# Token sums held in PSUM, the freed SBUF used for weights, and the last expert's second product taken bank by bank

### Which function is being tuned?

```python
h = h + mixer(rmsnorm(h, norm_mix[l]), ...)
h = h + moe(rmsnorm(h, norm_moe[l]), w_router[l], b_router[l], w1[l], b1[l], w2[l], b2[l])
return rmsnorm(h, norm_final)

# moe: each token goes to its 4 best experts by xt @ w_router + b_router, gate = softmax(top_val)
def expert_block(args):
    xb, e = args
    hh = xb @ w1[e] + b1[e]                      # w1[e]: 1024 x 2048
    glu = jnp.minimum(hh[:, 0::2], SWIGLU_LIMIT)
    lin = jnp.clip(hh[:, 1::2], -SWIGLU_LIMIT, SWIGLU_LIMIT)
    act = glu * jax.nn.sigmoid(SWIGLU_ALPHA * glu) * (lin + 1.0)
    return act @ w2[e] + b2[e]                   # w2[e]: 1024 x 1024
# out[token] = sum over its experts of gate * y
```

### What was edited?

`h` loses its own place in SBUF and lies at the start of `arena`; `arena` grows by as much as `h` took. Once the mixer is done, TensorE multiplies `h` by the identity into four PSUM banks (`sums_start`), every `combine` accumulates on top of them, and `add_up` is gone. The place of `h` then takes a chunk of w1 of item 1, so that all four chunks 0 to 3 of that item have places outside the ring, and the order of the loads of items 2 to 4 follows. The other uses of PSUM move to the four banks that are left. In the last item the two last chunks of w1 have a signal each, `combine` of the item before is done ahead of chunk 4, and transposes, copies and second product go in two halves, the first as soon as the first bank's activation is there. The final norm reads the sums from PSUM: ScalarE squares, then VectorE multiplies by the gain, then one engine scales each half of the tokens.

```diff
...
-ARENA = 9984
-WARM = 5
-EARLY = 3
+ARENA = 12032
+EARLY = 4
...
-        h = sb("h", [P, TC, D])
...
+        h = arena[:, 0:TC * D].rearrange("p (c n) -> p c n", c=TC)
+        at = [TC * D]
...
-        w1_early = [w1_extra[:, 0:2 * F], w1_extra[:, 2 * F:4 * F], arena[:, 0:2 * F]]
+        w1_more = arena[:, 0:4 * F]
+        w1_early = [w1_extra[:, 0:2 * F], w1_extra[:, 2 * F:4 * F], w1_more[:, 0:2 * F], w1_more[:, 2 * F:4 * F]]
+        SUM, UP, DOWN, ROWS, LOGIT = (0, 3), 6, 5, 2, (0, 6)
...
+            sp.wait_ge(h_taken, 1)
+            sp.wait_ge(xn2_ready, TC)
+            sp.dma_start(w1_early[2], w1_v[1, :, 1, 0, :]).then_inc(early_in[2], 16)
...
-            sp.wait_ge(w1_used, 6)
-            load_chunk(1, 3, early_in[3])
-            load_chunk(2, 2, w1_in[1])
-            sp.wait_ge(w1_used, KC)
-            load_pair(2, 0)
-            for g in range(2):
-                sp.wait_ge(w2_used, g + 1)
-                sp.dma_start(w2_slots(0, g), w2_half[2, :, g, :]).then_inc(w2_in[0][g], 16)
+            for a in (1, 0):
+                sp.wait_ge(w1_used, KC - 2 * a)
+                load_pair(2, a)
+            load_w2(2, 0)
...
+            sp.wait_ge(w1_used, KC + 6)
...
+            sp.wait_ge(w1_used, KC + 8)
+            sp.dma_start(w1_more, w1_pair[3, :, 1, :]).then_inc(early_in[1], 16)
+            load_w2(3, 1)
+            for a in (2, 3):
...
+            for a in (0, 1):
+                load_pair(4, a)
+            load_w2(4, 0)
...
+            for j in range(2):
+                sp.wait_ge(w1_used, KC * (n - 2) + KC - 1 + j)
+                sp.dma_start(w1_ring[:, KC - 2 + j, :], w1_v[bass.ds(e, 1), :, KC // 2 - 1, j, :].rearrange("e p n -> (e p) n")
+                             ).then_inc(last_up[j], 16)
...
-                link(pool.tensor_tensor(ss[:, c:c + 1], last_ss[:, 2 * c:2 * c + 1], last_ss[:, 2 * c + 1:2 * c + 2],
-                                        ALU.add))
-                inverse_rms(c, rstd3)
+                link(pool.tensor_scalar(ms[:, c:c + 1], last_ss[:, 2 * c:2 * c + 1], last_ss[:, 2 * c + 1:2 * c + 2], EPS,
+                                        ALU.add, ALU.add))
+                pool.tensor_tensor(rstd[:, c:c + 1], ms[:, c:c + 1], neg_half[:, 0:1], ALU.pow).then_inc(rstd3, 1)
...
-                    act.wait_ge(last_added, 2 * c + g + 1)
-                    act.activation(squares[:, c, row_half[g]], h[:, c, row_half[g]], ACT.Square,
+                    act.wait_ge(last_mm, 2 * c + g + 1)
+                    act.activation(squares[:, c, row_half[g]], psum[:, SUM[c] + g, :], ACT.Square, scale=D ** -0.5,
                                    accum_out=last_ss[:, 2 * c + g:2 * c + g + 1]).then_inc(sumsq3, 1)
-            for c in range(TC):
-                act.wait_ge(rstd3, c + 1)
-                act.wait_ge(weighted, c + 1)
-                act.activation(xn[:, c, row_half[1]], xn[:, c, row_half[1]], ACT.Copy, scale=rstd[:, c:c + 1]
-                               ).then_inc(final_act, 1)
+            act.wait_ge(rstd3, 1)
+            act.wait_ge(weighted, 2)
+            act.activation(xn[:, 0, :], xn[:, 0, :], ACT.Copy, scale=rstd[:, 0:1]).then_inc(final_act, 1)
...
-            def add_up(i):
-                for n_done, c in enumerate((1, 0)):
-                    dve.wait_ge(put_mm, TC * i + n_done + 1)
-                    dve.tensor_tensor(h[:, c, :], h[:, c, :],
-                                      psum[:, (6, 1)[c]:(8, 3)[c], :].rearrange("p a n -> p (a n)"),
-                                      ALU.add).then_inc(put_added, 1)
-                dve.wait_ge(put_added, TC * i + TC)
...
-                rows = slice(64 * q, 64 * q + 64)
-                ins = dve.tensor_tensor(act_r.rearrange("s (j p) -> s p j", j=4)[:, rows, :],
-                                        lin[:, cut].rearrange("s (p j) -> s p j", j=4),
-                                        sig[:, cut].rearrange("s (p j) -> s p j", j=4), ALU.mult)
-            ins.then_inc(act_ready, 1)
-            add_up(n - 2)
...
-                    dve.wait_ge(last_mm, 2 * c + g + 1)
-                    dve.tensor_tensor(h[:, c, row_half[g]], h[:, c, row_half[g]], psum[:, (6, 1)[c] + g, :], ALU.add
-                                      ).then_inc(last_added, 1)
-            dve.wait_ge(last_added, 4)
-            for c in range(TC):
-                dve.tensor_tensor(xn[:, c, row_half[1]], h[:, c, row_half[1]], gain_b[:, row_half[1]], ALU.mult
-                                  ).then_inc(weighted, 1)
-            for c in range(TC):
-                dve.wait_ge(rstd3, c + 1)
-                dve.scalar_tensor_tensor(out=xn[:, c, row_half[0]], in0=h[:, c, row_half[0]], scalar=rstd[:, c:c + 1],
-                                         in1=gain_b[:, row_half[0]], op0=ALU.mult, op1=ALU.mult).then_inc(final_dve, 1)
+                    dve.wait_ge(sumsq3, 2 * c + g + 1)
+                    dve.tensor_tensor(xn[:, c, row_half[g]], psum[:, SUM[c] + g, :], gain_b[:, row_half[g]], ALU.mult
+                                      ).then_inc(weighted, 1)
+            dve.wait_ge(weighted, 4)
+            dve.wait_ge(rstd3, 2)
+            dve.tensor_scalar(xn[:, 1, :], xn[:, 1, :], rstd[:, 1:2], None, ALU.mult).then_inc(final_dve, 1)
...
+            def sums_start(c, half):
+                return pe.matmul(psum[:, SUM[c] + half, :], ident[:, :], h[:, c, half * 512:(half + 1) * 512], start=True,
+                                 stop=False)
...
+            pe.wait_ge(top_ready, 1)
+            sums_start(0, 0)
...
-            for _ in range(WARM):
-                pe.matmul(psum[:, 6, 0:KC * E], ident[:, :], wr_sb[:, :, :].rearrange("p k e -> p (k e)"), start=True,
-                          stop=True)
+            sums_start(0, 1)
+            sums_start(1, 0)
...
+            sums_start(1, 1).then_inc(h_taken, 1)
...
-            def combine(i, reuse=True, start=True):
+            def combine(i):
                 pe.wait_ge(y_ready, i + 1)
                 pe.wait_ge(comb_ready, i + 1)
-                for c in (1, 0):
-                    if reuse:
-                        pe.wait_ge(put_added, TC * i - c)
+                for c in range(TC):
                     for g in range(2):
-                        last = pe.matmul(psum[:, (6, 1)[c] + g, :], comb[g * SLOTS:(g + 1) * SLOTS, c, :],
-                                         y_sb[g * SLOTS:(g + 1) * SLOTS, :], start=start, stop=True)
-                    last.then_inc(put_mm, 1)
-            def gated_bias(i):
-                pe.wait_ge(put_added, TC * i)
+                        pe.matmul(psum[:, SUM[c] + g, :], comb[g * SLOTS:(g + 1) * SLOTS, c, :],
+                                  y_sb[g * SLOTS:(g + 1) * SLOTS, :], start=False, stop=False)
...
             gather(1, 1)
+            transpose_act(0)
+            transpose_rows(1)
             pe.wait_ge(gate_ready, 2)
             for c in range(TC):
-                last = pe.transpose(psum[:, 1, c * P:(c + 1) * P], gate_t[:, c, :], ident[:, :])
+                last = pe.transpose(psum[:, UP + 1, T + c * P:T + (c + 1) * P], gate_t[:, c, :], ident[:, :])
             last.then_inc(gateT_mm, 1)
-            transpose_act(0)
-            transpose_rows(1)
             transpose_put(0, 0)
             down(0, 0, 16)
...
+                if k == 4:
+                    combine(n - 2)
+                    transpose_put(n - 1, 1, ROWS)
                 up_chunk(k, w1_ring[:, k, :], False)
-            pe.wait_ge(w1_in[3], 16 * n - 16)
+            pe.wait_ge(last_up[0], 16)
+            up_chunk(KC - 2, w1_ring[:, KC - 2, :], False)
+            pe.wait_ge(last_up[1], 16)
             for q in range(2):
-                for k in (KC - 2, KC - 1):
+                for g in range(2):
+                    last = pe.matmul(psum[g * SLOTS:(g + 1) * SLOTS, UP + q, :], xe[:, KC - 1, :],
+                                     w1_ring[:, KC - 1, g * F + q * 512:g * F + (q + 1) * 512], start=False, stop=True)
+                last.then_inc(bank_done, 1)
...
+            def last_down(t):
+                q = t // 2
+                pe.wait_ge(last_in[t], 16)
+                for j in range(2):
                     for g in range(2):
-                        last = pe.matmul(psum[g * SLOTS:(g + 1) * SLOTS, 3 + q, :], xe[:, k, :],
-                                         w1_ring[:, k, g * F + q * 512:g * F + (q + 1) * 512], start=False,
-                                         stop=k == KC - 1)
-                last.then_inc(bank_done, 1)
-            combine(n - 2)
-            transpose_act(n - 1)
-            transpose_put(n - 1, 1)
+                        last = pe.matmul(psum[g * SLOTS:(g + 1) * SLOTS, DOWN, :],
+                                         actT[:, 2 * q + j, (t % 2) * SLOTS:(t % 2 + 1) * SLOTS],
+                                         w2_ring[:, 1, 2 * t + j, g * 512:(g + 1) * 512], start=t == 0 and j == 0,
+                                         stop=t == 3 and j == 1)
```

(112 more changed lines are left out.)

90 lines of the change are left out of this document (47 added, 43 removed).

### Where does the old version spend its time?

How to read it: one execution, slowest core, us unless ns; L and a number is a source line. 1 busy time by engine, 2 the same in 40 slices (tenths; PEclk the granted TensorE clock), 3 DMA queues, 4 the chain that set the end, 5 groups by cost and what they waited for, 6 DMA issues and landing times.

```text
span 1091.4 us, 12351 instructions
## 1 busy us (share of the span) xinstructions
PE 1013.0 (93%) x4859; PEld 421.6 (39%) x4859; DVE 311.1 (29%) x615; ACT 154.8 (14%) x281; POOL 44.2 (4%) x102
## 2 busy tenths in 40 slices
PE   6999999999999999999999999999999999989986
PEld 5888754333333333233333333333333333323332
DVE  3775424222222222111222222222222222111223
ACT  4522231111110111000111111111111011100112
POOL 6131100000000000000000000000000000000000
PEclk9999999999999999999999999999999999998998
DMA  9943577999999999999999999999999999999993
GB/s 286 360 130 116 193 273 296 412 414 425 428 428 428 429 428 428 429 428 429 427 429 428 428 430 426 430 428 428 429 428 430 428 428 429 428 428 427 427 424 165
DMA packets 48729, 422.52 MB, mean 387 GB/s; under 512 B 10050, under 2 KB 21314, under 8 KB 23010
## 3 DMA queue, kind: packets, MB, share of 16 engines
q1 hardware_dynamic: 44848, 421.57, 93.1%
q10 hardware_dynamic: 3858, 0.63, 0.4%
HBM read 421.14 MB, written 1.05 MB: 387 GB/s over the span
## 4 chain that ended last, share of the span: by engine, by line
DMA 49%; PE 46%; DVE 2%; ACT 1%; issue 1%; ACTq 0%; POOL 0%; SPq 0%; DVEq 0%; POOLq 0%
DMA w_ring<-in_w_dram 49%; PE psum L1522 21%; PE psum L1543 7%; PE psum L1279 5%; PE psum L1401 3%; PE psum L1565 2%; PE psum L1489 1%; PE psum L1301 1%; PE psum L1504 1%; PE psum L1264 1%; PE psum L1323 1%; PE psum L1497 0%; PE psum L1574 0%; PE psum L1516 0%; PE psum L1480 0%
## 5 line engine op out<-in xcount | busy, mean ns | idle before, releaser
L1522 PE MATMUL psum<-w_ring,arena 128*64 128x512 f32 x1992 | 447.8, 597 | 53.0 <-DMA w_ring<-in_w_dram 52.0
L1522 PEld LDWEIGHTS psum<-w_ring,arena 128*64 128x64 f32 x1992 | 138.5, 137 | 343.4 <-issue 231.5
L1543 PE MATMUL psum<-w_ring,arena 128*64 128x512 f32 x1024 | 226.8, 595 | 2.4 <-ACT arena L739 0.5
L1113 DVE TENSOR_SCALAR arena<-psum 128x512 f32<-128x512 f32 x31 | 21.5, 692 | 640.8 <-PE psum L1522 640.8
L1543 PEld LDWEIGHTS psum<-w_ring,arena 128*64 128x64 f32 x1024 | 71.5, 137 | 137.0 <-issue 131.4
L748 ACT ACTIVATE arena<-arena 128x512 f32<-128x512 f32 x31 | 19.6, 631 | 509.8 <-DVE arena L1113 509.8
L1130 DVE TENSOR_TENSOR h<-h,psum 128x1024 f32<-128x1024 f32 x62 | 72.5, 1209 | 5.5 <-PE psum L1565 5.5
L1565 PE MATMUL psum<-arena 64*128 64x512 f32 x248 | 63.4, 631 | 0.0
L1489 PE MATMUL psum<-xn,arena 128*64 128x512 f32 x248 | 58.5, 592 | 0.0
L1279 PE MATMUL psum<-arena,w_ring 128*128 128x256 f32 x224 | 50.3, 382 | 0.0
L752 ACT ACTIVATE arena<-psum 128x512 f32<-128x512 f32 x32 | 19.1, 597 | 216.6 <-PE psum L1543 216.6
(11 more groups left out here) (266 smaller groups left out, 581.6 us busy)
## 6 DMA issues: line engine op xcount, KB each, us to landing
w_ring<-in_w_dram SPq DMA_DIRECT2D x182, 2048.0 KB, 24.2
w_ring<-in_w_dram SPq DMA_DIRECT2D x15, 1024.0 KB, 6.7
w_ring<-in_w_in_dram SPq DMA_DIRECT2D x11, 1024.0 KB, 13.4
w_ring<-in_w_out_dram SPq DMA_DIRECT2D x4, 1024.0 KB, 9.6
arena<-in_w_dram SPq DMA_DIRECT2D x2, 2048.0 KB, 12.5
h<-in_x_dram SPq DMA_DIRECT2D x2, 512.0 KB, 4.7
arena<-in_w_dram SPq DMA_DIRECT2D x1, 1024.0 KB, 7.3
out_dram<-xn SPq DMA_DIRECT2D x2, 512.0 KB, 2.6
```

What stands on the lines that cost most here:

```text
L1113: dve.tensor_scalar(glu, pairs[:, :, 0], LIMIT, None, ALU.min).then_inc(glu_ready, 1)
L1522: last = pe.matmul(psum[g * SLOTS:(g + 1) * SLOTS, 3 + q, :], xe[:, k, :], w[:, g * F + q * 512:g * F + (q + 1) * 512], start=False, stop= ...
L1543: last = pe.matmul(psum[g * SLOTS:(g + 1) * SLOTS, 5, :], actT[:, k % 4, (k // 4) * SLOTS:(k // 4 + 1) * SLOTS], w2_ring[:, b, k, g * 512: ...
```

### How fast was the old version?

| what | us |
|---|---|
| median of three executions | 1090.17 |
| the profiled execution, its own time | 1093.08 |
| its span in the profile | 1091.4 |
| TensorE busy (93% of the span) | 1013.0 |
| VectorE busy (29%) | 311.1 |
| ScalarE busy (14%) | 154.8 |
| DMA in the chain that ended last | 49% |
| TensorE in it | 46% |

### What happened to the run time?

The kernel needs nearly the same time, 0.19% less.

The kernel after takes 1088.26 us (median of 20 executions, 1086.15 to 1090.34), the kernel before in the same rounds 1090.38 us (1088.92 to 1092.13). The ratio is 0.9981, interval 0.9975 to 0.9988: 2.1 us faster, where 5.7 us were forecast.

A forecast was written before the change was run, and what follows sets the result against it. The weights were taken to bound the kernel from about 200 us to the last item, with the DMA full at 428 GB/s. Gains of 1.8 + 2.8 + 1.1 = 5.7 us gave 1084.5 us, range 1082.0 to 1087.8.

The forecast's parts named there:

- the head: Before about 200 us: 1 MB of weights loaded ahead, 2.45 us, less 0.6 us of added TensorE work; net gain 1.8 us.
- the end: Last item, behind the last w1 chunk: one chunk of products left instead of two, second product begins earlier; gain 2.8 us.
- the clock: TensorE's clock may fall in a wait, allowed for in a 2.8 us gain; falling in the last product costs 7 us.
- The long middle: From about 200 us to the last item: weights bound, so taking add-ups off VectorE and waits off combines gains nothing.
- the way to a slower kernel: Longer TensorE chain before item 0 and PSUM bank conflicts delay early loads, half clock in last product: 1093 us; slower 0.03.
- The norm: Final norm: ScalarE squares from PSUM without the addition before it, one addition less on GpSimd; gain 1.1 us.

### Why was the prediction wrong?

The forecast was 1084.5 us, 5.7 us less than before, and 1088.26 us was measured, 2.1 us less, outside the range of 1082.0 to 1087.8. The direction was right, the gain under half of the forecast.

The main cause: a gain of about 2 us at the head is what is left, because the end of the kernel gained nothing. In the last item the put-back of the item before (`combine` and its transposes) stands behind the wait for the third pair of w1 in program order, though it needs none of it. TensorE idled 2.5 us, and only then did the put-back, 2.3 us of work at full clock that would have fitted into the idle time; in this trace it did most of it at half clock. Moving these lines ahead of the wait, and nothing else, gave 1084.43 us, 6.3 us less than the kernel before in the same rounds and 3.8 us less than the kernel after by the medians. With the order kept and the idle time filled with products that nobody reads, the kernel took 1086.14 us. By the traces the loss of 3.9 us is 2.3 us of order and 1.6 us of clock; in two traces of variants in which the clock stayed up by itself it is the 2.3 us alone.

Point by point:

- The long middle, bound by the weights, was said to give nothing for VectorE's additions to h and their waits. Right: VectorE's busy time fell from 311.1 to 241.2 us, and the DMA still moved 429 GB/s there. Only the reading that TensorE waits for the weights from about 200 us on was off: the DMA was full by then, but the first pair in the chain of waits landed at 338.80 us (315.13 and 23.67).
- The head, 1.8 us net: 2.45 us for 1 MB less 0.6 us for more TensorE work. Right in size: 0.6 us of work was added, and the first pair that TensorE waits for in both landed 1.5 to 2.1 us earlier, counted from the issue of the second half of w2 of item 1. With all loads held back to where they were before, the kernel took 1090.67 us, as much as before (ratio 1.0001). But the reason was only half right. I put the gain on the idle DMA time between 150 and 180 us. Issuing that load some 15 us later, still with 1 MB more room, left the time at 1088.55 us: the DMA moved 429 GB/s between 190 and 200 us, where the kernel after has 347. As far as these two runs show, what counts is how far ahead the loads may be when the DMA gets full for good, not which hole they fill.
- The end, 2.8 us: this is the step that failed. The prediction took this term "With the combine out of the way". It wasn't out of the way: the second product began 13.1 us after the landing of the third pair, before the change 12.1 us. With the put-back ahead of the wait it was 9.2 us, and with the 0.5 us that the product takes longer for the transposes in its middle the gain is 2.4 us, near the forecast term.
- The clock was named in the 2.8 us of the end ("the clock may fall in a wait") and, as the way to a slower kernel, in the last product. It did fall in a wait, but far from the last product: in the wait for the third pair, so that the put-back ran at half clock. It fell in that wait before the change too (2.34 us idle, 0.51 from 1062 to 1065 us), at a cost of at most 0.3 us, since the fourth pair landed only at 1066.0 us. In the kernel after the last chunk had landed 4.1 us before TensorE came to it, and the fall cost 1.6 us. The Trainium skill, page "TensorE: Matmul & The Clock Gate", section "What's actually happening", says that "the default state is throttled, and activity releases the throttle". The trace of after agrees: behind an idle time of 2.5 us the clock was granted at 0.54 from 1058 to 1061 us and at 1.00 from 1062 us on, under steady work; the eight instructions of the put-back took 1.99 us at full clock and up to 3.67 us behind an idle time. But an idle time of this length doesn't always bring it down: in four traces with the put-back behind the wait and no filling, the idle time was 2.4 to 2.5 us, and the clock fell in two of them.
- The way to a slower kernel also named bank conflicts of the new PSUM places. None shows: the first product of item 1 takes 13.73 us (13.74 before), and the put-back of an item 1.92 us in both.
- The norm, 1.1 us: right, 1.3 us measured, from the end of the second product to the end of the span 9.8 us beside 11.1.

The sum with the put-back ahead: 1.5 to 2.1 at the head, 2.4 and 1.3 at the end, 5.2 to 5.8 us, where its median lay 6.3 us under the kernel before and 5.7 were forecast. What stays open: in the trace of after the last pairs lead by 3.3 us against the same event at the head, 1.2 us more than the lead of the head. In the traces of the variants that keep the lead, the third pair of the last item landed between 897.9 and 900.1 us after that event (898.5 in the kernel after, 901.8 before), so a single trace can't settle a microsecond there. Nor do the traces say why the kernel with its loads held back was no faster than before, though from the landing of the third pair to the end of the span it took 1.4 us less.

### What carries over to other kernels?

Work that is to fill a wait must stand ahead of it in the engine's program; look at the order of wait and work in the diff before counting it as hidden, and after the run look for an idle time ended by a DMA right in front of an instruction that doesn't need that DMA. In a stretch bound by DMA, more room for prefetch was worth its bytes once, at the rate of the full DMA (2.45 us for 1 MB, less 0.6 us of added work; 1.5 to 2.1 us were measured), and it mattered little in which of the earlier holes the bytes were moved. Behind an idle time of TensorE near the end, allow for half clock as well: here it cost 1.6 us behind 2.5 us of idle time in two of four traces. It costs that only if the work behind the wait isn't itself ahead of its data: in the kernel before the same fall cost at most 0.3 us. The Trainium skill, page "Perfetto Trace Analysis", section "Matmul Optimizations", has it so that matmuls should "execute back-to-back in batches". One trace goes with it: with four filling instructions of 1.98 us in all in the idle time, whose result nobody reads, the clock stayed up, and from the landing of the awaited weights to the end it took 1.6 us less than in the two unfilled traces in which it fell. Two unfilled traces kept it up as well, so that the filling did it is not shown.

### What did the hardware show that I had not expected?

- About the same idle time doesn't always bring the clock down: in two traces of the kernel after, 2.53 and 2.52 us idle were followed by a granted clock of 0.5, and in the kernel before 2.34 us were; in two variants with the order of the kernel after, 2.39 us idle were not.
- Three idle times of 1.10, 1.24 and 0.47 us with four transposes among them were followed by a granted clock of 0.57, in the middle of the second product (1067 to 1070 us).
- The start of the first projection varies by 3 us between executions of nearly the same program (43.65 to 46.72 us), more than the change itself gives. Twenty executions of each kernel gave a gain of 2.1 us an interval of some 0.7 us to either side; an event inside the trace takes the shift at the start out of a single execution.
